# Two-layer hybrid mixer: the output projection cut into eight half-steps, and each token tile normalised alone

## What was changed

Each column half of the projection is cut into four half-steps (two blocks k of mixed channels, 12 matmuls for both token tiles). The first half-step of wo0 (channels of branch d) stands in group five, the first of wo1 in group six, each between the transposed probabilities and the outputs. The second of wo0 (channels of branch c) stands before the transposes of the mixed rows, the second of wo1 after them. The rest of wo0 follows, then the rest of wo1, token tile 0 first. Weight units are split in the order in which they are used, so units of the two halves of w_out alternate at first. The pooling product moves from group five to group two. The squares are summed in halves of 512, as each quarter of the sum is added, and each token tile has its own inverse deviation and is normalised alone. ScalarE runs a small Sqrt after its last unit of a layer.

```diff
                  ("q", 0): ("q", 0), ("q", 1): ("q", 256), ("k", 0): ("k", 0), ("k", 1): ("k", 256)}
 JOB_UNITS = 2
 
-SPLIT_ROWS = ("z", "v", "wo0", "wo1")
+SPLIT_ROWS = ("z", "v")
 ROW_UNITS = 4
-BETWEEN_GROUPS = ("c_c", "c_x", "c_b", "c_g", "pool")
+BETWEEN_GROUPS = ("c_c", "c_x", "c_b", "c_g")
+POOL_AT = 1
+OUT_UNITS = 8
 SPLIT_BETWEEN = sum(name in SPLIT_COLUMNS for name in BETWEEN_GROUPS)
 
 
@@ -195,12 +197,22 @@
                 scores(groups[n + 1])
             if n < len(BETWEEN_GROUPS):
                 job((l, BETWEEN_GROUPS[n]))
-            outputs(tag)
-        for tt in range(TT):
-            job((l, "mixT", tt))
-        for hf in range(2):
-            for tt in range(TT):
-                job((l, f"wo{hf}", tt))
+            if n == POOL_AT:
+                job((l, "pool"))
+            if n == 4:
+                for tt in range(TT):
+                    job((l, "wo0", tt), by=units[0] + 6)
+            if n == 5:
+                job((l, "wo1", 0))
+                job((l, "wo1", 1), by=units[0] + OUT_UNITS)
+                units[0] += OUT_UNITS
+                for kt in range(2):
+                    job(tag + ("pT", kt))
+                job(tag + ("o",), (plan[groups[4] + ("pT", 0)][0],))
+                job((l, "mixT", 0), (plan[groups[4] + ("o",)][0],))
+                job((l, "mixT", 1), (plan[tag + ("pT", 0)][0],))
+            else:
...
+        OUT_ORDER = (3, 2, 0, 1)
+
+        def out_unit(l, hf, q):
+
+            return by_units[(l, "wo1", 1)] - OUT_UNITS + (2 * q + hf if q < 2 else 2 + 2 * hf + q)
...
+                def out_products(hf, q, tiles=range(TT)):
+
+                    u = out_unit(l, hf, q)
+                    pe.wait_ge(unit_split.sem, u + 1)
+                    w_hi, w_lo = (by_k(w[:, u % UNITS, :], 2) for w in (unit_hi, unit_lo))
+                    for tt in tiles:
+                        ps = bank((l, f"wo{hf}", tt))
+                        for i in range(2):
+                            k = 2 * OUT_ORDER[q] + i
+                            t_hi, t_lo = (t[:, k, tt * P:(tt + 1) * P] for t in (xg_hi, xg_lo))
+                            pe.matmul(ps[:, :], t_hi, w_hi[:, i, :], start=(q == i == 0), stop=False)
+                            pe.matmul(ps[:, :], t_hi, w_lo[:, i, :], start=False, stop=False)
+                            ins = pe.matmul(ps[:, :], t_lo, w_hi[:, i, :], start=False, stop=(q == 3 and i == 1))
+                    if tiles[-1] == TT - 1:
+                        ins.then_inc(units_free, 1)
+                    elif q == 3:
+                        fill(ins, (l, f"wo{hf}", 0))
+
                 for n, tag in enumerate(groups):
                     if n + 1 < len(groups):
                         layer_scores(groups[n + 1])
                     name = BETWEEN_GROUPS[n] if n < len(BETWEEN_GROUPS) else None
-                    if name in SPLIT_COLUMNS:
+                    if name is not None:
                         split_channel_rows((l, name), range(0, 1))
-                    elif name is not None:
+                    if n == POOL_AT:
                         pool_product(l)
+                    if name is None:
+                        for tt in range(TT):
+                            claim((l, f"wo{n - 4}", tt))
                     turn_probs(tag)
-                    if name in SPLIT_COLUMNS:
+                    if name is not None:
                         split_channel_rows((l, name), range(1, JOB_UNITS))
+                    else:
+                        pe.wait_ge(mix_split.sem, mix_split.at(l, 1))
+                        out_products(n - 4, 0)
                     _, _, vals, column = operands[tag[1]]
                     outputs(tag, lambda kt, h: vals[:, kt, column:column + HD])
+                pe.wait_ge(mix_split.sem, mix_split.at(l, 2))
+                out_products(0, 1)
                 for tt in range(TT):
                     pe.wait_ge(mixr.sem, mixr.at(l, tt + 1))
                     transposes((l, "mixT", tt), [mixN[:, tt, n * P:(n + 1) * P] for n in range(4)])
-                pe.wait_ge(mix_split.sem, mix_split.at(l, 1))
+                out_products(1, 1)
                 for tt in range(TT):
                     wait_drained(pe, (l, "mixT", tt))
-                for hf in range(2):
-                    split_rows([(l, f"wo{hf}", tt) for tt in range(TT)])
+                for q in (2, 3):
+                    out_products(0, q)
+                for tt in range(TT):
+                    for q in (2, 3):
+                        out_products(1, q, range(tt, tt + 1))
...
+            def inverse_deviation(l, tt):
+
+                dve.wait_ge(sumsq.sem, sumsq.at(l, 3 + tt if l else 2 * (tt + 1)))
+                m = stat[:, 0, tt:tt + 1]
+                step(V.tensor_tensor(m, m, stat[:, 3, tt:tt + 1], ALU.add))
+                invert_mean_squares(D, EPS, m, stat[:, 1, tt:tt + 1], invms)
+                dve.wait_ge(rstd_s.sem, rstd_s.at(l, tt + 1))
+
+            def normalise(l, tt):
+
+                inverse_deviation(l, tt)
+                normed.fire(V.tensor_scalar(hn[:, tt, :], x[:, tt, :], stat[:, 2, tt:tt + 1], None, ALU.mult))
+
+            def add_output(l, hf, tt):
+
+                ps = wait_filled(dve, (l, f"wo{hf}", tt))
+                r = x[:, tt, hf * 512:(hf + 1) * 512]
+                drains(V.tensor_tensor(r, r, ps[:, :], ALU.add), (l, f"wo{hf}", tt))
...
-                dve.wait_ge(sumsq.sem, sumsq.at(l, TT))
-                invert_mean_squares(D, EPS, stat[:, 0, :], stat[:, 1, :], invms)
-                dve.wait_ge(rstd_s.sem, rstd_s.at(l, 1))
-                for tt in range(TT):
-                    normed.fire(V.tensor_scalar(hn[:, tt, :], x[:, tt, :], stat[:, 2, tt:tt + 1], None, ALU.mult))
-                for tt in range(TT):
-                    for hf in range(2):
-                        copy_T((l, "hT", tt, hf), tt, hf, normw[:, l, :])
+                normalise(l, 0)
+                if l:
+                    add_output(l - 1, 1, 1)
+                copy_T((l, "hT", 0, 0), 0, 0, normw[:, l, :])
+                normalise(l, 1)
+                copy_T((l, "hT", 0, 1), 0, 1, normw[:, l, :])
+                for hf in range(2):
+                    copy_T((l, "hT", 1, hf), 1, hf, normw[:, l, :])
...
+                    if n == 5:
+                        dve.wait_ge(mix_high.sem, mix_high.at(l, 2))
+                        mix_split.fire(low_of(xg_lo[:, 4:6, :], mixT[:, 4:6, :], xg_hi[:, 4:6, :]))
...
+                    if n == POOL_AT:
+                        pooled_channels()
                     if BETWEEN_GROUPS[n:n + 1] == ("c_x",):
                         convolution()
-                    if BETWEEN_GROUPS[n:n + 1] == ("pool",):
-                        pooled_channels()
-                    if n < SPLIT_BETWEEN:
...
-                dve.wait_ge(mix_high.sem, mix_high.at(l, 1))
-                mix_split.fire(low_of(xg_lo[:, 4:8, :], mixT[:, 4:8, :], xg_hi[:, 4:8, :]))
-                for tt in range(TT):
-                    dve.wait_ge(mix_high.sem, mix_high.at(l, tt + 2))
+                    split_weights(1)
+                    if n == 3:
+                        dve.wait_ge(mix_high.sem, mix_high.at(l, 1))
+                        mix_split.fire(low_of(xg_lo[:, 6:8, :], mixT[:, 6:8, :], xg_hi[:, 6:8, :]))
+
+                for tt in range(TT):
+                    dve.wait_ge(mix_high.sem, mix_high.at(l, tt + 3))
                     r = (slice(None), slice(0, 4), slice(tt * P, (tt + 1) * P))
                     ps = bank((l, "mixT", tt))[:, :].rearrange("p (a b) -> p a b", a=4)
                     drains(low_of(xg_lo[r], ps, xg_hi[r]), (l, "mixT", tt))
-                split_weights(2 * ROW_UNITS - UNITS)
-                for hf in range(2):
-                    for tt in range(TT):
-                        ps = wait_filled(dve, (l, f"wo{hf}", tt))
-                        r = x[:, tt, hf * 512:(hf + 1) * 512]
-                        drains(V.tensor_tensor(r, r, ps[:, :], ALU.add), (l, f"wo{hf}", tt))
-
...
-            dve.wait_ge(sumsq.sem, sumsq.at(LAYERS, TT))
-            invert_mean_squares(D, EPS, stat[:, 0, :], stat[:, 1, :], invms)
-            dve.wait_ge(rstd_s.sem, rstd_s.at(LAYERS, 1))
-            dve.wait_ge(vec_loaded, 16)
...
+            def final_rows(tt):
+
+                inverse_deviation(LAYERS, tt)
+                dve.wait_ge(vec_loaded, 16)
                 h0_ready.fire(V.scalar_tensor_tensor(x[:, tt, :], x[:, tt, :], stat[:, 2, tt:tt + 1], vec[:, 0, :],
                                                      ALU.mult, ALU.mult))
-            for tt in range(TT):
-                for hf in range(2):
-                    copy_T(("hT", tt, hf), tt, hf)
+
+            final_rows(0)
+            add_output(LAYERS - 1, 1, 1)
+            copy_T(("hT", 0, 0), 0, 0)
+            final_rows(1)
+            copy_T(("hT", 0, 1), 0, 1)
+            for hf in range(2):
+                copy_T(("hT", 1, hf), 1, hf)
...
```

(116 more changed lines are left out.)

## The program it belongs to

```python
h = rmsnorm(x, norm_w)                      # x * rsqrt(mean(x*x) + eps) * norm_w, per token
p = split_cols(h @ w_in)
o_a = dsa_mixer(...)                        # attention over the 64 best keys of an index score ("dsa")
o_b = nsa_mixer(...)                        # compressed + selected ("slc") + window ("win") attention, gated
o_c = shortconv_mixer(p['c_b'], p['c_c'], p['c_x'], conv_w)
o_d = pool_mixer(p['d_u'], pool_w, pool_scale)
mixed = concatenate([silu(p['a_gate']) * o_a, silu(p['b_gate']) * o_b,
                     silu(p['c_gate']) * o_c, silu(p['d_gate']) * o_d], axis=-1)
x = x + mixed @ w_out                       # (256, 1024) @ (1024, 1024)
```

## Baseline

| | |
|---|---|
| time, median of 3 (range) | 957.36 us (956.32 to 959.05) |
| profiled execution, its own time | 961.68 us |
| span of the profiled execution | 959.9 us |
| busy: TensorE, VectorE, ScalarE | 858.2 us (89%), 566.9 us (59%), 452.8 us (47%) |
| mean granted TensorE clock | 0.912 |
| load of one half of w_out (2048 KB), issue to landing | 7.9 us, median |
| chain that ended last, by engine | PE 83%, DVE 9%, ACT 5%, issue 2% |

### One profiled run, no edit

The page is one execution under the profiler, slowest core; times in us unless marked ns, Lnnn a source line. Parts: engine busy times, 40 slices in busy tenths (PEclk is TensorE's granted clock), DMA queues, the critical chain, the costliest instruction groups (busy, mean ns, idle before and its releaser), DMA issues.

```text
span 959.9 us, 11281 instructions
## 1 busy us (share of the span) xinstructions
PE 858.2 (89%) x4398; PEld 685.4 (71%) x4398; DVE 566.9 (59%) x863; ACT 452.8 (47%) x714; POOL 66.0 (7%) x112
## 2 busy tenths in 40 slices
PE   5999979799997869988998689999989999999991
PEld 4777967577796659976753678888867767777770
DVE  2364753345574367642224674454557988888885
ACT  2236652224664353542211144443456776777762
POOL 1123030112203000011100000000000000000000
PEclk9999979799997988995569589999999999999995
DMA  9554161244523324520010372545538988988941
GB/s 308 149 185 175 36 149 66 86 130 160 176 89 109 114 84 137 208 93 1 0 45 0 114 281 88 186 183 199 199 144 309 358 334 311 366 330 326 353 171 44
DMA packets 54933, 163.07 MB, mean 170 GB/s; under 512 B 10081, under 2 KB 22625, under 8 KB 50785
## 3 DMA queue, kind: packets, MB, share of 16 engines
q1 hardware_dynamic: 45264, 156.09, 45.2%
q10 hardware_dynamic: 9456, 5.74, 2.8%
q0 software_dynamic: 160, 0.52, 0.2%
HBM read 161.30 MB, written 1.05 MB: 169 GB/s over the span
## 4 chain that ended last, share of the span: by engine, by line
PE 83%; DVE 9%; ACT 5%; issue 2%; DMA 1%; POOL 0%; ACTq 0%; DVEq 0%; POOLq 0%
PE bank L693 15%; PE bank L1056 12%; PE bank L1058 11%; PE bank L1057 11%; PE bank L716 4%; PE bank L718 4%; PE bank L717 4%; PE bank L732 3%; PE bank L997 3%; PE bank L733 2%; PE bank L734 2%; PE bank L749 2%; PE bank L1037 2%; PE bank L788 1%; DVE unit_low L1174 1%
## 5 line engine op out<-in xcount | busy, mean ns | idle before, releaser
L1174 DVE TENSOR_TENSOR unit_low<-weight_ring,unit_high 128x1024 fp32r<-128x1024 f32 x256 | 312.1, 1232 | 147.5 <-ACT unit_high L1652 144.5
L1652 ACT ACTIVATE unit_high<-weight_ring 128x1024 fp32r<-128x1024 f32 x256 | 269.1, 1063 | 178.6 <-PE bank L1058 123.5
L1056 PE MATMUL bank<-unit_high,sorted_high 128*128 128x512 f32 x320 | 130.1, 407 | 5.3 <-DVE unit_low L1174 5.3
L1057 PE MATMUL bank<-unit_low,sorted_high 128*128 128x512 f32 x320 | 127.7, 399 | 0.0
L1058 PE MATMUL bank<-unit_high,sorted_low 128*128 128x512 f32 x320 | 127.5, 398 | 0.0
L693 PE MATMUL bank<-weight_ring,normed_T 128*128 128x296 f32 (+4 forms) x320 | 98.4, 468 | 1.1 <-DVE normed_T L1170 1.1
L716 PE MATMUL bank<-tokens_high,unit_high 128*128 128x256 f32 x320 | 93.0, 291 | 6.0 <-DVE unit_low L1174 6.0
L718 PE MATMUL bank<-tokens_high,unit_low 128*128 128x256 f32 x320 | 90.7, 283 | 0.0
L717 PE MATMUL bank<-tokens_low,unit_high 128*128 128x256 f32 x320 | 90.7, 283 | 0.0
L693 PEld LDWEIGHTS bank<-weight_ring,normed_T 128*128 128x128 f32 x320 | 62.7, 198 | 32.4 <-issue 17.7
L1056 PEld LDWEIGHTS bank<-unit_high,sorted_high 128*128 128x128 f32 x320 | 60.8, 190 | 24.9 <-issue 5.5
(11 more groups left out here) (253 smaller groups left out, 1164.4 us busy)
## 6 DMA issues: line engine op xcount, KB each, us to landing
weight_ring<-in_w_gate SPq DMA_DIRECT2D x16, 2048.0 KB, 7.8
weight_ring<-in_w_up SPq DMA_DIRECT2D x16, 2048.0 KB, 8.1
weight_ring<-in_w_down SPq DMA_DIRECT2D x16, 2048.0 KB, 8.0
weight_ring<-in_w_in SPq DMA_DIRECT2D x12, 2048.0 KB, 8.3
weight_ring<-in_w_out SPq DMA_DIRECT2D x6, 2048.0 KB, 7.9
weight_ring<-in_w_in SPq DMA_DIRECT2D x4, 1536.0 KB, 10.0
weight_ring<-in_w_in SPq DMA_DIRECT2D x4, 1024.0 KB, 7.3
weight_ring<-in_w_in SPq DMA_DIRECT2D x2, 1184.0 KB, 8.1
```

The lines of the kernel that those rows point to most:

```text
L1056: pe.matmul(dst[:, :], t_hi, w_hi, start=first, stop=False)
L1057: pe.matmul(dst[:, :], t_hi, w_lo, start=False, stop=False)
L1174: return V.tensor_tensor(out_, whole, high.bitcast(F32), ALU.subtract)
L1652: return nc.scalar.activation(out_, in_, func, **kw)
```

## Timing with the edit

New time over old: 0.9885, so faster.

The changed kernel takes 946.96 us (median; 946.01 to 947.97) against 958.2 us before: 11.2 us less, ratio 0.9885, 95% interval 0.9865 to 0.9906. Its profiled execution has a span of 944.2 us at a mean granted clock of 0.919, where the kernel before had 959.9 us and 0.912. The two spans lie 15.7 us apart, more than the medians, as the profiled execution of the kernel before took 961.68 us, 3.5 us over its median; 12.7 us of that arise in the two layers that were changed, the rest in the untouched second block. The medians are the measure, and the traces tell where.

A forecast was written before the change was run, and what follows sets the result against it. TensorE, running in order, was taken to be held by chains of short work; 5.0 (half-steps net of stall) + 8.0 (tail) - 0.5 (start) + 3.0 (clock) = 15.5 us saved, so 942 us, range 932 to 951.

The forecast's parts named there:

- Filled waits: Ahead of the projection, four half-steps (11.2 us) move into softmax waits and around transposes, filling about 4.5 of 5.0 us idle.
- a shorter end of each layer: From projection end to transposes, the last transposed tile is ready about 4.3 us earlier, 3.7 us in the second layer.
- the clock after each layer's end: A clock standing less long at its lower level after a shorter pause saves some 3 us over both layers.
- the price of the late load: ScalarE stalls 3.3 us at the second unit split, awaiting w_out's second half; charged 2.0 us per layer.
- the start: At the kernel's start, extra round trips cost 0.5 us.
- its way to a slower kernel: Stall leaves TensorE at lower clock through four half-steps (19 us, both layers), filled waits give nothing: 972 us; slower 0.04.
- half-steps net of the stall: Waits filled less the late load's charge: 4.5 - 2.0 = 2.5 us per layer, 5.0 us in all.

## Afterwards

### Why the prediction was right, and which terms were off

The forecast was 942 us (932 to 951) with a 92% chance of a gain; the kernel took 946.96 us. The direction and the range held; the gain was 11.2 us instead of about 15.5 us. Filled waits and a shorter end of each layer came as forecast. Three terms did not: the clock after each layer's end, the price of the late load, and the start.

**The main cause.** The gain comes from putting four of the eight half-steps of the output projection into waits of TensorE, ahead of and between the last short chains of each layer. With all eight put back behind the transposes, and everything else of the change kept, the kernel took 961.3 us instead of 947.0 us: 14.4 us. In layer 0 that stretch was 45.0 us long against 37.2 us, 3.6 us of the difference idle time of TensorE and 4.2 us slower matmuls, at a mean granted clock of 0.73 against 0.86. That is what the half-steps are worth in the changed kernel. The change also shortens the end of each layer, but its order of units brings a late load and its tile-wise start a longer one; these two losses are why the whole gains 11.2 us and not more.

**Waits filled: right in kind and close in size.** The prediction had 5.0 us idle in the last 17 us before the projection and expected 4.5 us of it to be filled per layer. Over the stretch from the outputs of group four to the end of the projection, idle time fell from 5.1 to 1.2 us in layer 0 and from 5.3 to 1.4 us in layer 1: 3.9 us each. The stretch shrank by more, 6.7 and 6.1 us. The rest is busy time: the pooling product left the stretch for an earlier group, where it took 0.86 us of the chain, and the matmuls ran at a mean granted clock of 0.86 in place of 0.81 and 0.84.

**The clock: the step that failed.** The prediction expected 3 us from a clock that would stand less long at its lower level (1.2 GHz of 2.4) after the shorter pause at a layer's end. It did not come there: the 64 matmuls that open layer 1 took 20.31 us before and 20.60 us after, at a mean granted clock of 0.91 and 0.90, still partly at the lower level. Behind the second layer the same first products of the second block took 80.36 us before and 80.26 us after. A gain by the clock came in the stretch with the projection instead: less the pooling product, its matmuls were busy 2.0 us less in layer 0 and 1.4 us less in layer 1. The lower level costs 0.43 us per matmul of 512 columns, the full one 0.23 us. The Trainium skill, in "TensorE: Matmul & The Clock Gate", section "Wait — 56ns, not 53.3ns?", gives 426.7 ns and 215.7 ns start to start for 512 columns; the trace agrees at the lower level and shows 0.233 us, 8% more, at the full one.

**The late load: seen, priced too low.** The prediction read that the new order of units makes ScalarE wait for the second half of w_out, put the wait at 3.3 us and charged 2.0 us per layer for it. ScalarE waited 4.65 us in layer 0 (the load was issued at 119.2 us and took 8.1 us), and TensorE stood idle 2.1 and 1.7 us right behind it. With c_b ahead of c_x, which frees the ring slot a group earlier, the kernel took 938.4 us, 8.6 us less; with the joint end put back in both, the same reordering was worth 6.0 us. By the first pair's traces the wait had cost 3.1 us in layer 0 and 3.6 us in layer 1; of the rest, some 2 us lie in the matmuls that open layer 1. The charge of 2.0 us matches the first idle time behind the stall and leaves out what comes after it, which the traces show in two forms. One is the clock: in the changed kernel's layer 0 TensorE came back from the wait at the lower clock, and the outputs of group four took 3.66 us instead of 1.75 us. The other is the delayed work of ScalarE: with the position rows loaded early, TensorE in layer 0 came back at the full clock (1.97 us), but later stood idle 2.26 us, not 1.36 us, for exponentials that ScalarE reached late, and the wait cost 2.9 us. The prediction had a lower clock behind the stall only in its way to a slower kernel.

**The tile-wise end: right at the two ends, small in the time.** 4.3 us after the first layer and 3.7 us after the second were forecast; 10.74 us became 6.40 us, and 11.02 us became 7.37 us, 4.3 and 3.7 us. With the joint end put back the kernel took 1.7 us longer, which its spread does not tell from nothing (948.63 us, 947.2 to 949.69), and with c_b ahead of c_x in both 4.3 us longer, or 3.2 us by the ratios to the kernel before. The trace of the first of these two runs gives 3.9 us, 6.7 us at the two ends less 2.8 us at the start; 2.1 us of it are hidden by faster matmuls at the opening of layer 1. So the tile-wise end, with the longer start that it brings, is worth some 1 to 4 us of the 11.2 us. The table load ahead of need takes 1.28 us off the chain. The Trainium skill, in "ScalarE: Activation LUTs", section "What ACT_TABLE_LOAD costs", counts about 2.66 us for a switch, a drain of 1.38 us included; the trace does not agree on the drain: in the kernel before the Sqrt started 0.01 us after a load of 1.28 us, and in the changed kernel the loads at 129.38 and 132.75 us are followed by the next instruction after 0.01 us too. "Perfetto Trace Analysis", section "Optimizing Scalar/DVE Operations", also in the Trainium skill, holds that when these engines are not saturated but cause bubbles on others, smaller instructions may let work complete sooner; the trace agrees: squares in halves of 512 and by token tile left 0.73 us on the chain where 2.19 us stood.

**The start: the term that was mis-sized.** "Extra round trips at the start cost 0.5 us"; they cost 2.8 us (first projection matmul at 13.8 before, 16.6 us after). With tile-wise deviations ScalarE waits for tile 1's mean square, which VectorE makes only after it has copied the first half of tile 0's transposes, and only then issues the small load of position rows. TensorE's last transpose ahead of the projection then waits 2.6 us for that load. With the load issued before that wait the projection began at 14.7 us, which puts 1.9 us on the late issue and 0.9 us on the tile order, good to some 0.7 us, by which the load's own length differs between runs.

**The sum.** Forecast: 5.0 (half-steps net of the stall) + 8.0 (ends) - 0.5 (start) + 3.0 (clock) = 15.5 us. Read from the traces of the two layers: 7.5 + 8.0 - 2.8 = 12.7 us, where 7.5 us holds the half-steps, the stall, the pooling product and the clock together. The medians say 11.2 us; the 1.5 us between is not assigned. The same 64 matmuls that open layer 1 differ by up to 2.3 us from run to run.

### What to carry to other kernels

Work that is ready early is worth most in the waits of a short dependent chain, since it saves the idle time and kept TensorE's clock up here: against the run with all eight half-steps behind the transposes the clock's part (4.2 us) was as large as the idle time (3.6 us), and against the kernel before it was 2.0 and 1.4 us beside 3.9 us per layer. When the order of consumption changes, follow each load back to the event that frees its buffer, and price more than the first engine that runs dry: what stands behind the waiting instruction on its own engine, and the clock at which TensorE comes back. A chain cut into tiles on two engines in program order can hold back an unrelated instruction behind it: issue small loads ahead of such round trips.

### What was not expected of the hardware

The time of the matmuls after a layer's end, and with it the granted clock, does not follow the length of the pause in these runs. The 64 matmuls that open layer 1 took 18.55 us after ends of 5.85 us and of 10.0 us, and 20.3 to 20.9 us after ends of 6.2 to 6.4 us and of 10.1 to 10.7 us. The first had a mean granted clock of 1.00, and those of the kernel before and the changed kernel 0.91 and 0.90. What decides it is open; it moves a run by about 2 us without any change in the code there, and a difference of that size between two traces should not be put down to an edit.
